# TensorE's expert loop: the first block's number kept in a register, the end read inside the block

## The chip, the cores and the metric

The kernel runs on one core of a Trainium2 chip. The metric is the device time in microseconds (us); a time is the median of some runs. Five engines run their own instruction streams and meet through semaphores: TensorE (PE, with its weight loads shown apart as PEld), VectorE (DVE), ScalarE (ACT), GpSimd (POOL) and SyncE (SP), which here only issues transfers from HBM.
## The reference, cut to what matters

One step of a streaming encoder: a mixer (an S5 branch and an mLSTM branch, merged by gates) and behind it a mixture of experts. The change touches only the mixture of experts, over 320 tokens (256 of a prompt, 64 of running streams), each sent to 4 of 32 experts:

```python
def moe(x, w_router, b_router, w_gate_up, b_gate_up, w_down, b_down):
    logits = jnp.dot(x, w_router) + b_router
    top_val, top_idx = lax.top_k(logits, TOP_K)          # 4 of 32
    gates = jax.nn.softmax(top_val, axis=-1)
    ...                                                  # tokens sorted by expert, padded to blocks
    def expert_block(args):
        xb, e = args
        gu = jnp.dot(xb, w_gate_up[e]) + b_gate_up[e]    # 1024 -> 2048
        g = jnp.minimum(gu[:, :D_FF], SWIGLU_LIMIT)
        up = jnp.clip(gu[:, D_FF:], -SWIGLU_LIMIT, SWIGLU_LIMIT)
        hdn = (up + 1.0) * (g * jax.nn.sigmoid(SWIGLU_ALPHA * g))
        return jnp.dot(hdn, w_down[e]) + b_down[e]       # 1024 -> 1024
    ...                                                  # rows back to their tokens, weighted by gates
```

All weights are float32: 8 MB of w_gate_up and 4 MB of w_down for each expert.

## The kernel before, in words

**Two parts.** Until about 336 us of the profiled execution the kernel does the mixer, the router and the tables of the experts. From there to about 1258 us it goes through the experts, and behind that it normalises and stores the output.

**Blocks.** The tokens of an expert are taken in blocks of 64 slots. How many blocks each expert has depends on the data, so the kernel counts them on the chip: `cum` holds 33 integers in SBUF, and expert e owns the blocks `cum[e]` to `cum[e+1]`, at least one each. With this input there are 32 blocks, one an expert. VectorE writes `cum` (lines 1779 to 1784) and then raises the semaphore `cum_ready` (line 1785). Right behind that it writes the columns of the first block, `x_columns(0)` (line 1789), which raises `xe_ready`.

**The weights' ring.** An expert's 12 MB are loaded as 6 chunks of 2 MB, four of w_gate_up (c = 0 to 3) and two of w_down, by SyncE on one queue, into a ring of 8 places (line 386). The six chunks of expert 0 and the first two of expert 1 are issued before or shortly after the tables are done. From the third chunk of expert 1 on, SyncE issues a chunk only when TensorE has done with the one that lies in its place: TensorE raises `chunks_used` by one at the end of each chunk's matmuls, and SyncE waits for a number of these.

**TensorE's loop.** The outer loop (line 958) has 8 turns of 4 experts; the body of each of the four is written out. `expert(turn_, r)` reads two numbers out of `cum` into registers (lines 905 and 906, each with a check of its bounds behind it) and then loops over the blocks g between them (line 907). A block is, in this order: wait for `gu_read` and `xe_ready`; chunks c = 0 to 3 of w_gate_up (line 916, 16 float32 matmul records a chunk), and behind each of c = 0, 1 and 2 a `combine` (line 897), which waits for `added`, raised by VectorE's add of the result of the combine before (line 1797); in c = 3 the bias (line 925); transposes (line 497), the gather of the next block's columns (line 883), again transposes, the bias of the down projection (line 942), and two chunks of w_down (line 955). Ahead of the whole loop stands a wait for `cum_ready` (line 902), since the register loads need `cum`.

**Other engines.** DVE, ACT, POOL and SP have loops of their own over the same experts and read the same two numbers; the change leaves them as they are.

Of the kernel before, what the change touches and what calls it, by code (L numbers as in the profile page):

```python
# [28 lines left out]
NE, TOPK, FF = 32, 4, 1024  # L29
FK = FF // P  # L30
SLOT = 64
MAXB = -(-T // SLOT)
# [55 lines left out]
def hybrid_stream_step(nc, a, out):  # L88

    with ExitStack() as ctx:  # L90
        def sb(name, shape, dt=F32):
            return ctx.enter_context(nc.sbuf_tensor(name, shape, dt))
# [3 lines left out]
        def S(name):  # L96
            if name not in sems:
                sems[name] = ctx.enter_context(nc.semaphore(name))
            return sems[name]
# [34 lines left out]
        cum = sb("cum", [1, NE + 1], I32)  # L134
# [43 lines left out]
        r = Space(ring)  # L178
# [119 lines left out]
        for g in range(18):  # L298
            c = 256 * g if g < 10 else GATE0 + 2 * H + 256 * (g - 10)
# [69 lines left out]
        def slot(r, c):  # L369

            return (r * CHUNKS + c) % RING

        def loads(turn_, r, c):

            return turn_ * (TURN * CHUNKS // RING) + (r * CHUNKS + c) // RING + 1
# [118 lines left out]
        def _(pe):  # L494
            def turn(dst, src, n):

                return pe.transpose(dst, src, ident[0:n, 0:n])  # L497
# [380 lines left out]
            def gather(need):  # L878

                pe.wait_ge(S("p_ready"), need)  # L880
                for k in range(DK):
                    for n, (q, i) in enumerate(PARTS):
                        mm = pe.matmul(psum[:, XB, k * SLOT:(k + 1) * SLOT], parts[:, q, i, k * P:(k + 1) * P], pb[:, i, :],  # L883
                                       start=(n == 0), stop=(n == len(PARTS) - 1))
                mm.then_inc(S("gathered"), 1)

            def combine(g, i):

                t0, n = TILES[i]
                if i == 0:  # L890
                    pe.wait_ge(S("osb_ready"), g + 1)
                    pe.wait_ge(S("pt_ready"), g + 1)
                pe.wait_ge(S("added"), 6 * g + (2 * i + 2))
                pe.sem_inc(S("combine_go"), 1)
                for hf in range(2):
                    s64 = slice(SLOT * hf, SLOT * hf + SLOT)
                    mm = pe.matmul(psum[0:n, CB + hf, :], pt[s64, t0:t0 + n], osb[s64, :], start=True, stop=True)  # L897
                mm.then_inc(S("combined"), 1)

            pe.wait_ge(S("sel_ready"), 3)  # L900
            pe.wait_ge(S("bias_placed"), 24 * 16)
            pe.wait_ge(S("cum_ready"), 1)
            def expert(turn_, r):
                e = turn_ * TURN + r
                first = pe.value_load(cum[0:1, bass.ds(e, 1)], min_val=0, max_val=NE * MAXB)
                end = pe.value_load(cum[0:1, bass.ds(e + 1, 1)], min_val=1, max_val=NE * MAXB)
                with pe.Fori(first, end) as g:
                    pe.wait_ge(S("gu_read"), 2 * g + 2)
                    pe.wait_ge(S("xe_ready"), g + 1)
                    for c in range(GU_CHUNKS):  # L910
                        pe.wait_ge(S(f"w_landed{slot(r, c)}"), 16 * loads(turn_, r, c))
                        for k in range(2):
                            for gu in range(2):
                                for hf in range(2):
                                    base = slot(r, c) * WIDE + k * CHUNK + gu * FF + hf * 512
                                    mm = pe.matmul(psum[SLOT * hf:SLOT * hf + SLOT, GB + gu, :], xeT[:, GU_CHUNKS * k + c, :], big[:, base:base + 512],  # L916
                                                   start=(c + k == 0), stop=(c == GU_CHUNKS - 1 and k == 1), skip_group_check=True)
                                if c == GU_CHUNKS - 1 and k == 1 and gu == 0:
                                    mm.then_inc(S("gate_done"), 1)
                            if c == GU_CHUNKS - 1 and k == 0:  # L920
                                pe.wait_ge(S("csel_ready"), g + 1)
                                for gu in range(2):
                                    for hf in range(2):
                                        base = gu * FF + hf * 512
                                        pe.matmul(psum[SLOT * hf:SLOT * hf + SLOT, GB + gu, :], csel, bgu3[0:3 * NE, base:base + 512],  # L925
                                                  start=False, stop=False, skip_group_check=True)
                        mm.then_inc(S("chunks_used"), 1)
                        if c < 3:
                            combine(g, c)
                    pe.wait_ge(S("pw_ready"), g + 1)  # L930
                    for i, (t0, n) in enumerate(TILES):
                        mm = turn(psum[:, PTB, t0:t0 + n], pw[0:n, i, :], n)
                    mm.then_inc(S("pt_done"), 1)
                    gather(g + 4)
                    pe.wait_ge(S("hm_ready"), g + 1)
                    pe.wait_ge(S("lo_ready"), g + 1)
                    for m in range(4):
                        mm = turn(psum[:, (HB, UB)[m // 2], m % 2 * P:(m % 2 + 1) * P], hm[:, :, m], P)
                        if m % 2 == 1:
                            mm.then_inc(S("turned"), 1)  # L940
                    for hf in range(2):
                        mm = pe.matmul(psum[SLOT * hf:SLOT * hf + SLOT, DB, :], csel, bd3[:, hf * 512:(hf + 1) * 512],  # L942
                                       start=True, stop=False, skip_group_check=True)
                    mm.then_inc(S("csel_used"), 1)
                    for c in range(DN_CHUNKS):
                        k_down = slot(r, GU_CHUNKS + c)
                        pe.wait_ge(S(f"w_landed{k_down}"), 16 * loads(turn_, r, GU_CHUNKS + c))
                        for m in range(4):
                            if c == 0 and m == 0:
                                pe.wait_ge(S("lo_ready"), g + 2)  # L950
                            if c == 0 and m == 2:
                                pe.wait_ge(S("hi_copied"), g + 2)
                            for hf in range(2):
                                base = k_down * WIDE + m * D + hf * 512
                                mm = pe.matmul(psum[SLOT * hf:SLOT * hf + SLOT, DB, :], hT[:, m, c, :], big[:, base:base + 512],  # L955
                                               start=False, stop=(c == DN_CHUNKS - 1 and m == 3), skip_group_check=True)
                        mm.then_inc(S("chunks_used"), 1)
            with pe.Fori(0, NE // TURN) as turn_:
                for r in range(TURN):
                    expert(turn_, r)  # L960
# [17 lines left out]
        def _(act):  # L978
# [34 lines left out]
            def gate_part(_):  # L1013
                act.wait_ge(S("gate_mm"), 1)
                nc.scalar.copy(gpart, psum[:, 5, 0:T]).then_inc(S("gpart_ready"), 1)

            def gate_sum(_):
                act.wait_ge(S("gate_mm"), 2)
                act.wait_ge(S("bcol_landed"), 48)
                do(nc.scalar.activation(rows[R_IG], psum[0:H, 5, 0:T], ACT.Identity, bias=bcol[0:H, 0:1]))  # L1020
                do(nc.scalar.activation(rows[R_LF], psum[32:32 + H, 5, 0:T], ACT.Identity, bias=bcol[32:32 + H, 0:1]))
                act.sem_inc(S("gate_rows"), 1)

            def softplus(_):
                act.wait_ge(S("fabs"), 1)
                do(nc.scalar.activation(rows[R_A], rows[R_B], ACT.Exp, scale=-1.0))
                nc.scalar.activation(rows[R_AL], rows[R_A], ACT.Ln, bias=1.0).then_inc(S("softplus"), 1)
# [837 lines left out]
```

## Time and profile before

| what | value |
|---|---|
| median of 3 runs | 1271.97 us (1271.74 to 1273.61) |
| the profiled execution, its own time | 1272.08 us |
| its span, first to last instruction | 1270.4 us |
| granted TensorE clock, mean | 0.989 |
| TensorE busy | 1230.2 us, 97% |
| VectorE, GpSimd, ScalarE busy | 465.4, 242.9 and 174.7 us |
| read from HBM | 437.39 MB |

The busy time of an engine says how much of the span it had something in it. The chain of waits goes further: it starts from the last instruction and follows back, at each step, what released it. Register instructions, branches and semaphore waits have no row of their own; the time they take shows as "issue", or as the idle time ahead of the next row. Matmuls overlap and their ends are modelled, so a busy TensorE can still have slack.

### The profile page before, as it was taken

The numbers are of one execution on the slowest core, as the hardware profiler recorded it, in microseconds if no ns is written. First come the engines' busy times: TensorE is split into PE (matmuls) and PEld (weight loads), VectorE is DVE, ScalarE is ACT, GpSimd is POOL, SyncE is SP. The second block draws the span as 40 slices with busy tenths as digits, with TensorE's granted clock in tenths as the row PEclk, the third lists the DMA queues.
The fourth block names the chain that finished last, engine by engine and source line by source line (L and its number), as shares of the span: only waits on it lengthen the run. The fifth ranks groups of instructions, "written<-read, shape, count | busy, mean of one in ns | idle before, by whom it ended". The sixth has DMA issues, their size and how long they took to land.

```text
span 1270.4 us, 21490 instructions
## 1 busy us (share of the span) xinstructions
PE 1230.2 (97%) x7739; PEld 553.7 (44%) x7740; DVE 465.4 (37%) x915; ACT 174.7 (14%) x311; POOL 242.9 (19%) x438
## 2 busy tenths in 40 slices
PE   7999999999899999999999999999999999999997
PEld 4666666668533333333334333333333333333332
DVE  6667767333522332222223222222223322222224
ACT  4651105214400000000000000000000000000002
POOL 2067760000211111111111211111111121111100
PEclk9989999999799999999999999999999999999999
DMA  8323232459699999999999999999999999999994
GB/s 227 99 68 100 87 105 75 155 184 385 231 393 428 428 427 428 429 427 429 429 428 429 429 429 428 428 428 429 429 428 429 429 428 429 428 429 427 428 429 187
DMA packets 69352, 440.31 MB, mean 347 GB/s; under 512 B 13024, under 2 KB 42376, under 8 KB 44744
## 3 DMA queue, kind: packets, MB, share of 16 engines
q1 hardware_dynamic: 66952, 438.72, 83.9%
q10 hardware_dynamic: 2368, 1.15, 0.3%
q8 instruction: 21, 0.34, 0.1%
q14 instruction: 11, 0.09, 0.0%
HBM read 437.39 MB, written 1.87 MB: 346 GB/s over the span
## 4 chain that ended last, share of the span: by engine, by line
PE 68%; DMA 25%; DVE 4%; issue 1%; SPq 0%; ACT 0%; DVEq 0%; POOL 0%; ACTq 0%; POOLq 0%
DMA big<-in_w_gate_up_dram 25%; PE psum L916 23%; PE psum L519 14%; PE psum L955 13%; PE psum L897 5%; PE psum L883 4%; PE psum L497 3%; PE psum L797 3%; PE psum L531 1%; PE psum L628 1%; PE psum L925 1%; PE psum L942 1%; DMA cst<-in_consts_dram 0%; PE psum L639 0%; DVE acc L1836 0%
## 5 line engine op out<-in xcount | busy, mean ns | idle before, releaser
L916 PE MATMUL psum<-big,m 128*64 128x512 f32 x2048 | 473.6, 599 | 13.0 <-DMA big<-in_w_gate_up_dram 10.0
L1797 DVE TENSOR_TENSOR acc<-acc,psum 128x512 f32<-128x512 f32 (+1 forms) x192 | 123.1, 681 | 583.4 <-PE psum L897 583.4
L916 PEld LDWEIGHTS psum<-big,m 128*64 128x64 f32 x2048 | 137.4, 137 | 320.0 <-issue 257.2
L955 PE MATMUL psum<-big,m 128*64 128x512 f32 x1024 | 226.8, 595 | 0.0
L519 PE MATMUL psum<-big,m 128*128 128x320 f32 x576 | 167.6, 447 | 3.2 <-issue 1.9
L1353 POOL COPY m<-uT 96x64 bf16 x32 | 7.5, 235 | 662.1 <-PE psum L942 661.7
L519 PEld LDWEIGHTS psum<-big,m 128*128 128x128 f32 x576 | 109.7, 195 | 55.1 <-issue 15.7
L955 PEld LDWEIGHTS psum<-big,m 128*64 128x64 f32 x1024 | 70.7, 137 | 134.1 <-issue 127.9
L897 PE MATMUL psum<-m 64*128 64x512 f32 (+1 forms) x384 | 106.7, 632 | 0.0
L1239 ACT ACTIVATE m<-m 128x512 f32<-128x512 f32 x32 | 20.2, 630 | 561.1 <-DVE m L1810 561.1
L1362 POOL TENSOR_SCALAR m<-cst,m 128x128 f32<-128x128 f32 x96 | 75.0, 792 | 7.7 <-POOL m L1357 7.7
L883 PE MATMUL psum<-m 128*128 128x64 bf16 x2048 | 65.3, 193 | 0.0
L883 PEld LDWEIGHTS psum<-m 128*128 128x128 bf16 x2048 | 61.5, 98 | 2.2
L897 PEld LDWEIGHTS psum<-m 64*128 64x128 f32 (+1 forms) x384 | 25.5, 167 | 77.9 <-issue 77.9
L497 PE MATMUL psum<-cst,m 128*128 128x128 f32 (+1 forms) x258 | 49.6, 303 | 6.8 <-DVE m L1383 6.8
L1244 ACT ACTIVATE m<-psum 128x512 f32<-128x512 f32 x32 | 19.1, 597 | 232.6 <-PE psum L955 232.6
L497 PEld LDWEIGHTS psum<-cst,m 128*128 128x128 f32 (+1 forms) x258 | 33.5, 178 | 38.6 <-issue 38.1
L1810 DVE TENSOR_SCALAR m<-psum 128x512 f32<-128x512 f32 x32 | 22.1, 692 | 64.4 <-PE psum L916 64.4
L1347 POOL TENSOR_SCALAR m<-cst,m 128x64 bf16<-128x64 f32 x96 | 40.6, 442 | 9.2 <-POOL m L1340 9.2
L519 PE MATMUL psum<-uT,m 128*128 128x320 f32 x128 | 35.9, 435 | 1.2 <-PE psum L519 1.2
L1005 ACT ACTIVATE big<-psum 128x320 f32<-128x320 f32 x36 | 15.7, 435 | 109.6 <-PE psum L519 107.6
L519 PEld LDWEIGHTS psum<-uT,m 128*128 128x128 f32 x128 | 23.8, 190 | 12.2 <-issue 3.1
(283 smaller groups left out, 851.2 us busy)
## 6 DMA issues: line engine op xcount, KB each, us to landing
big<-in_w_gate_up_dram SPq DMA_DIRECT2D x128, 2048.0 KB, 29.4
big<-in_w_down_dram SPq DMA_DIRECT2D x64, 2048.0 KB, 31.1
m<-in_w_in_dram SPq DMA_DIRECT2D x18, 1024.0 KB, 5.2
m<-in_w_s_glu_dram SPq DMA_DIRECT2D x8, 512.0 KB, 4.3
m<-in_w_out_dram SPq DMA_DIRECT2D x3, 1024.0 KB, 5.7
acc<-in_x_prompt_dram SPq DMA_DIRECT2D x4, 512.0 KB, 5.4
m<-in_w_ml_out_dram SPq DMA_DIRECT2D x2, 1024.0 KB, 5.0
big<-in_w_out_dram SPq DMA_DIRECT2D x1, 1024.0 KB, 7.6
```

The costliest lines, as they stand in the source:

```text
L497: return pe.transpose(dst, src, ident[0:n, 0:n])
L519: mm = pe.matmul(bank(j)[:, 0:T], w[:, k, col:col + P], rhs[:, k, :], start=(k == 0), stop=(k == kk - 1))
L797: mm = pe.matmul(PJ[j % 2][at:at + n, 0:w], gS[:, k, t0:t0 + n], wo[gg][:, k, c:c + w], start=(k == 0), stop=(k == DK - 1), skip_group_che ...
L883: mm = pe.matmul(psum[:, XB, k * SLOT:(k + 1) * SLOT], parts[:, q, i, k * P:(k + 1) * P], pb[:, i, :], start=(n == 0), stop=(n == len(PART ...
L897: mm = pe.matmul(psum[0:n, CB + hf, :], pt[s64, t0:t0 + n], osb[s64, :], start=True, stop=True)
L916: mm = pe.matmul(psum[SLOT * hf:SLOT * hf + SLOT, GB + gu, :], xeT[:, GU_CHUNKS * k + c, :], big[:, base:base + 512], start=(c + k == 0), ...
L955: mm = pe.matmul(psum[SLOT * hf:SLOT * hf + SLOT, DB, :], hT[:, m, c, :], big[:, base:base + 512], start=False, stop=(c == DN_CHUNKS - 1 a ...
L1239: nc.scalar.activation(sg, gm, ACT.Sigmoid, scale=ALPHA).then_inc(S("sg_ready"), 1)
L1347: ts(pb[:, i, :], cst[:, C_SLOT:C_SLOT + SLOT], cur[:, i:i + 1], None, ALU.is_equal).then_inc(S("pool_p"), 1)
L1362: ts(pw[:, i, :], cst[:, C_SLOT:C_SLOT + P], cur[:, i:i + 1], cur[:, 3 + i:4 + i], ALU.is_equal, ALU.mult).then_inc(S("pool_pw"), 1)
L1797: v.tensor_tensor(x, x, psum[0:n, CB + hf, :], ALU.add).then_inc(S("added"), 1)
L1810: v.tensor_scalar(gm, psum[:, GB, :], LIMIT, None, ALU.min).then_inc(S("gu_read"), 1)
```

## The change

TensorE no longer reads an expert's two numbers ahead of its loop over blocks. Two registers are set up once: `first`, set to 0, and `end`. `first` goes into the loop as it stands. `end` is read from `cum[e+1]` inside the block, behind the matmuls of chunk c = 2 and ahead of the third combine, without the check of bounds; it is read again in each block of the expert. Behind the loop `end` is copied to `first` for the next expert. The wait for `cum_ready` moves from ahead of all experts to ahead of this read, in the first of the four bodies. Nothing that is computed changes.

```diff
             pe.wait_ge(S("sel_ready"), 3)
             pe.wait_ge(S("bias_placed"), 24 * 16)
-            pe.wait_ge(S("cum_ready"), 1)
+            first = pe.alloc_register("pe_first")
+            end = pe.alloc_register("pe_end")
+            pe.reg_mov(first, 0)
+
             def expert(turn_, r):
                 e = turn_ * TURN + r
-                first = pe.value_load(cum[0:1, bass.ds(e, 1)], min_val=0, max_val=NE * MAXB)
-                end = pe.value_load(cum[0:1, bass.ds(e + 1, 1)], min_val=1, max_val=NE * MAXB)
-                with pe.Fori(first, end) as g:
+                with pe.Fori(pe.snap(first, min_val=0, max_val=NE * MAXB), end) as g:
                     pe.wait_ge(S("gu_read"), 2 * g + 2)
                     pe.wait_ge(S("xe_ready"), g + 1)
...
                         mm.then_inc(S("chunks_used"), 1)
+                        if c == 2:
+                            if r == 0:
+                                pe.wait_ge(S("cum_ready"), 1)
+                            pe.reg_load(end, cum[0:1, bass.ds(e + 1, 1)])
                         if c < 3:
                             combine(g, c)
...
                         mm.then_inc(S("chunks_used"), 1)
+                pe.reg_mov(first, end)
```

TensorE's program around the entry to the experts, as built from the kernel before. L858 is the last matmul of the gather of the first block, L958 the outer loop, L905 to L907 the two loads and the loop over blocks, L909 and L911 the waits for `gu_read` and `xe_ready`, L916 the first chunk:

```order
L858 MATMUL psum<-m 128x64 x16
L958 UNCONDITIONAL_BRANCH
L958 ISA
L905 TENSOR_LOAD cum
L905 ISA x2
L906 ISA
L906 TENSOR_LOAD cum
L906 ISA x2
L907 UNCONDITIONAL_BRANCH
L907 ISA
L909 REGISTER_ALU
L911 ISA
```

And the same place after the change (the lines have moved by up to six numbers):

```order
L858 MATMUL psum<-m 128x64 x16
L964 UNCONDITIONAL_BRANCH
L964 ISA
L908 UNCONDITIONAL_BRANCH
L908 ISA
L910 REGISTER_ALU
L912 ISA
L917 MATMUL psum<-big,m 64x512 x8
```

The two loads and the five instructions around them are gone between the gather and the first matmul of the first block. Inside the block, TensorE's program between the second and the third combine, before:

```order
L916 MATMUL psum<-big,m 64x512 x8
L893 REGISTER_ALU
L897 MATMUL psum<-m 128x512 x2
L916 MATMUL psum<-big,m 64x512 x8
L893 REGISTER_ALU
L897 MATMUL psum<-m 64x512 x2
```

and after:

```order
L917 MATMUL psum<-big,m 64x512 x8
L893 REGISTER_ALU
L897 MATMUL psum<-m 128x512 x2
L917 MATMUL psum<-big,m 64x512 x8
L932 ISA
L932 TENSOR_LOAD cum
L893 REGISTER_ALU
L897 MATMUL psum<-m 64x512 x2
```

One load and one register instruction for its address came in behind the matmuls of chunk c = 2. At the boundary of two experts the same seven instructions as at the entry are gone, and one for the copy of the register came in.

## Rows read from the trace of the kernel before

**Rows 1.** The page: engine TensorE, clock and memory rate in 40 slices of the span.

```profile
PE 1230.2 (97%) x7739; PEld 553.7 (44%) x7740; DVE 465.4 (37%) x915; ACT 174.7 (14%) x311; POOL 242.9 (19%) x438
...
GB/s 227 99 68 100 87 105 75 155 184 385 231 393 428 428 427 428 429 427 429 429 428 429 429 429 428 428 428 429 429 428 429 429 428 429 428 429 427 428 429 187
```

**Rows 2.** Chain of waits, 860 to 1257 us: start, duration, what.

```profile
855.87 34.87 DMA big<-in_w_gate_up_dram
890.74 0.04 issue
890.78 1.94 PE psum L916 x8
...
1207.84 35.28 DMA big<-in_w_gate_up_dram
1243.12 0.04 issue
1243.16 1.94 PE psum L916 x8
...
1250.69 7.01 PE psum L955 x32
```

**Rows 3.** Chain of waits in the middle of the experts.

```profile
509.61 3.43 PE psum L916 x16
513.05 1.06 PE psum L897 x4
514.11 3.58 PE psum L916 x16
517.69 1.06 PE psum L897 x4
518.75 3.58 PE psum L916 x16
522.33 1.01 PE psum L897 x4
...
530.80 6.98 PE psum L955 x32
537.78 3.43 PE psum L916 x16
```

**Rows 4.** Busy time by stage: PE, PEld, DVE, ACT, POOL, clock, DMA share, GB/s.

```profile
340.00:344.00 4.00, 4.00 (x18) 1.08 (x14) 0.00 (x0) 0.00 (x0) 3.07 (x6) 0.77 0.48 203
344.00:346.00 2.00, 2.00 (x12) 0.67 (x12) 0.85 (x2) 0.00 (x0) 0.28 (x2) 1.00 0.62 115
346.00:360.00 14.00, 14.00 (x100) 4.99 (x97) 5.15 (x9) 0.63 (x1) 1.46 (x4) 1.00 0.98 380
365.00:372.00 7.00, 7.00 (x34) 2.15 (x30) 0.00 (x0) 0.60 (x1) 1.84 (x6) 1.00 0.94 358
372.00:400.00 28.00, 28.00 (x187) 10.41 (x185) 7.94 (x13) 1.61 (x3) 4.46 (x10) 1.00 1.00 426
```

**Rows 5.** SyncE's issues after the first freed place, in order of time.

```profile
344.08 0.34 SPq L386 DMA_DIRECT2D big<-in_w_gate_up_dram  x1
365.39 0.33 SPq L386 DMA_DIRECT2D big<-in_w_gate_up_dram  x1
372.25 0.33 SPq L386 DMA_DIRECT2D big<-in_w_gate_up_dram  x1
```

**Rows 6.** Chain of waits at the entry to the experts.

```profile
336.32 0.18 DVE cum L1784
336.51 0.03 issue
336.53 0.02 DVEq L1785
336.55 0.09 issue
336.64 0.70 DVE m L1789
337.34 1.64 issue
338.99 5.05 PE psum L916 x16
```

**Rows 7.** Busy time by stage around the entry, columns as in rows 4.

```profile
335.00:338.00 3.00, 1.00 (x16) 0.84 (x16) 2.54 (x12) 1.28 (x1) 0.00 (x0) 0.50 0.99 415
338.00:341.80 3.80, 2.81 (x8) 0.99 (x10) 0.65 (x3) 0.00 (x0) 2.05 (x7) 0.50 0.96 412
341.90:345.00 3.10, 3.10 (x14) 0.73 (x10) 0.00 (x0) 0.00 (x0) 2.38 (x4) 1.00 0.05 16
```

**Rows 8.** VectorE in order of time, around the second combine of a block.

```profile
514.15 1.29 DVE L1797 TENSOR_TENSOR acc<-acc,psum 128x512 f32<-128x512 f32 x2 [11.36 <-PE psum L897]
518.80 1.28 DVE L1797 TENSOR_TENSOR acc<-acc,psum 128x512 f32<-128x512 f32 x2 [3.36 <-PE psum L897]
```

**Rows 9.** TensorE's waits between 330 and 1260 us: total, times, longest.

```profile
PE psum L916 <- DMA big<-in_w_gate_up_dram: 10.0, 52, 0.2
PE psum L916 <- issue: 3.0, 1, 3.0
PE psum L858 <- DVEq L1775: 1.2, 1, 1.2
PE psum L973 <- ACT m L1244: 1.0, 1, 1.0
```

## The prediction

> **What bounds the kernel now.** I read the page first. TensorE is busy for 97% of the span, which invites the view that anything taken off TensorE shortens the kernel. The row of memory rates beside it says otherwise: from the 13th slice of 40 on it stands at 427 to 429 GB/s up to the last but one [rows 1]. Two resources look full, and only one can set the end.
>
> The chain of waits, read from its end, decides. The last thing the experts wait for is a chunk of w_gate_up, landed at 1243.12 us; behind it lies a fixed tail of TensorE, ScalarE and VectorE work. The same wait, on the same chunk of an earlier expert, ended at 890.74 [rows 2]. That is 12 experts in 352.38 us, 29.37 us each: the period of the memory. In the middle of the experts the chain is TensorE alone, and the first chunk's matmuls start at 509.61 and again at 537.78: 28.17 us, the period of TensorE [rows 3]. So TensorE needs 1.20 us less for a block than the memory. It starts with a ring of eight full places and eats that lead up; until it is gone the chain shows TensorE, although the transfers are already running back to back.
>
> So the end is: the moment from which transfers run without a gap, plus the bytes that are left, plus the tail. The view by stages shows that moment. Between 344 and 346 us the memory moves 115 GB/s, between 346 and 360 it moves 380, between 365 and 372 it moves 358, and from 372 on 426 [rows 4]. In the hungry stretch SyncE issues at 344.08, 365.39 and 372.25 (the first, fifth and seventh of seven), and the first of these comes as the first chunk's matmuls end, 338.99 + 5.05 = 344.04 [rows 5, 6]. TensorE's own pace in its first block sets when the stream gets going. Only what moves this first block moves the end; what is saved at later experts is saved from TensorE, which then waits longer for the memory.
>
> **What leaves the boundaries of the experts: nothing gained.** 31 times two register loads and their checks leave TensorE's sequencer. At the boundary before, the matmuls of L955 start at 530.80, last 6.98 and end at 537.78, where the next expert's L916 starts [rows 3]. No gap is left in which a load could be seen: the sequencer runs ahead of the array and does the loads while queued matmuls of L955 run. TensorE's waits say the same: in 930 us the only idle time on "issue" is one piece of 3.0 us [rows 9]. Cover: 6.98 us of L955. If it were not there, a gain here would still only be slack against the memory. Term: 0.
>
> **What leaves the entry: the one term.** That piece of 3.0 us is the entry. `cum` is written at 336.50, TensorE is released by `cum_ready`, and its first matmul starts at 338.99. The other thing it needs, `xe_ready`, comes with the end of L1789 at 337.34 [rows 6]. Before, both loads and the loop's set-up stand behind `cum_ready` and ahead of the wait for `xe_ready`; they outlast it by 1.64 us. After, nothing but a few register moves stands there, TensorE already waits for `xe_ready`, and the start follows L1789 by a hand-over. The rows between 336.51 and 336.64 show a semaphore and an issue of 0.13 us together [rows 6]; I take 0.15. The start moves from 338.99 to 337.49, by 1.50 us. The second condition, that chunk 0's weights are there, is no limit: they have been loaded long before.
>
> The Trainium skill, in "DMA: Bandwidth & Descriptors", section "Latency and other measured facts", puts a floor of about 600 ns under a tensor_load. By it two loads would be an estimated 1.2 us, and the gain 1.2 rather than 1.5; the trace has no row for a load alone, only the 1.64 us for what outlasts `xe_ready`, so it neither bears this out nor contradicts it.
>
> **What the clock takes of it.** TensorE's granted clock is 0.50 (1.2 GHz) up to 341.8 and 1.00 (2.4 GHz) from 341.9 on, behind some us in which the engine had little to do (0.98 of 3 us in 335 to 338) [rows 7]. The first 16 matmuls took 5.05 us at that, against 3.43 for the same in a later block [rows 3, 6]. If the clock comes back at the same moment, about 341.85, then 1.50 us more at half speed do 0.75 us of work, and the first chunk ends 0.75 us earlier. If it comes back as long after the restart as before, the whole 1.50 carries over. The rows do not tell these apart; I take the middle, 1.1 us, and keep 0.75 and 1.50 as ends.
>
> **What comes in: a load and an address instruction in each block.** They stand behind chunk c = 2's matmuls and ahead of the wait for `added` of the third combine. In the block of 509.61, VectorE's add that the second combine waits for ends at 514.15 + 1.29 = 515.44, the second combine's matmuls start at 517.69; the add that the third waits for ends at 518.80 + 1.28 = 520.08, and its matmuls start at 522.33 [rows 3, 8]. So the sequencer is let go 2.25 us ahead of the array, puts in the combine and the 16 records of chunk 2, and then stands still until 520.08 in any case. The load falls into that standing time, and 2.25 us of queued matmuls still lie behind it. Price by rows, if nothing hid it: above 0, since it cannot give time back, and at most 2.44 us, all that lay between `cum_ready` and the first matmul for two loads with checks (336.55 to 338.99) [rows 6]; half of that, 1.2 us, is nearest for one. What would queue behind it is the third combine, then chunk 3, whose `chunks_used` SyncE waits for. I take 0. The `cum_ready` wait in it is met 10 us before it is asked. The read of `cum` is repeated for an expert with more blocks; here each has one.
>
> The skill's "TensorE: Matmul & The Clock Gate", in its opening table, gives TensorE's queue a depth of 64 instructions. Chunk 2 and the combine together would fit, so by that rule too the sequencer reaches the load before the array runs dry; this trace shows the 2.25 us of lead, not the depth.
>
> **The register copy** behind each expert: one instruction in place of seven, hidden with them. 0.
>
> **Sum.** First chunk −1.1 (−0.75 to −1.50), boundaries 0, load in the block 0. All seven issues of the hungry stretch follow TensorE's first block, so they move by the same, and with them the landing at 1243.12 and the tail. The profiled execution had 1272.08 (span 1270.4 and 1.7 around it): 1271.0. The median shown is 0.11 lower, which gives 1270.9 us, −0.09%. What a measurement can tell from no change is about 0.2%, 2.5 us; the forecast lies inside it.
>
> **The rivals.**
>
> *The clock comes back with the earlier start.* Were it back before 341.85, the half-speed work would shrink too. At the extreme, no half speed at all: 1.50 + (5.05 − 3.62), where 3.62 is the 2.86 us at half speed counted half and the 2.19 us behind it whole: 2.93 us. Halfway between 1.50 and 2.93 is 2.2: 1269.8 us. For it: TensorE has work earlier, in a stretch that had little. Against: in the profiled execution the clock stayed at 0.50 for 2.8 us of unbroken matmuls before it rose [rows 7], longer than the 1.5 us that are added. Chance 0.13.
>
> *The gain is not passed on.* The last two chunks of expert 1's early ones may still be under way, or another wait, `csel_ready` or `pw_ready` from POOL, which does not start earlier, may hold the first block. For it: the memory still moves 203 GB/s in 340 to 344. Against: it falls to 115 by 344 to 346, so the queue is empty as the first place comes free [rows 4], and POOL's results are wanted only some 14 us into the block. Time 1272.0. Chance 0.12.
>
> *The load in the block is not hidden* (the other side). Mechanism: the register load has to wait for matmuls already queued, or the lead is shorter than I read, and the array stands still behind chunk 2. In the first block every us of it delays the freed places of chunks 3, 4 and 5; in later blocks up to 1.20 us goes into TensorE's slack. With 1.2 us exposed the start's gain is just used up: 1272.0. It turns slower from 1.1 us on. At 2.44 us a block would take 30.61, TensorE would be the bound throughout, and 30 blocks by 1.24 more plus 1.3 would give 1272.0 + 38.5 = 1310. Against it: the same kind of load at the boundary passes a full queue without a gap [rows 3, 9]. Chance 0.05, of which 0.03 for a visible loss.
>
> *Boundary loads were exposed after all.* It would show as a TensorE period shorter than 28.17 us; the end would stay where it is, since the memory sets it. It adds nothing to the time, 1270.9, and no chance of its own.
>
> **How the numbers follow.** Forecast (−0.75 to −1.5) 0.70, the clock rival 0.13, no gain 0.12, load exposed 0.05. Predicted time 1270.9. Range: the forecast's own 1270.4 to 1271.3, the clock rival down to 1269.1, no gain at 1272.0, and the runs of before alone spread over 1.9 us; I take 1269.4 to 1272.5. Faster by over 0.2% (under 1269.4) needs the clock rival near its extreme or a low draw: 0.09. Slower by over 0.2% needs an exposed load: 0.03. Within 0.2%: 0.88.
>
> **What would show it.** In the chain at the entry, the 1.64 us of issue behind L1789 become about 0.15, and the first L916 group starts some 1.5 us earlier against `cum`'s write. SyncE's issue of 344.08 comes 0.75 to 1.5 us earlier. The period in the middle stays at 28.17 us, at the end 29.37, and the three combines of a block stay 4.64 and 4.64 us apart. Wrong it is if the third combine comes later in the block, if transfers in 372 us and after are no longer at 426 to 429 GB/s, or if the gain is more than 3 us.

## The result

The changed kernel takes 1268.13 us (median of 9 runs, 1266.56 to 1269.27) against 1271.97 us (9 runs, 1270.11 to 1273.61): ratio 0.9974, 95% interval 0.9965 to 0.9983, so 2.2 to 4.5 us faster, 3.3 us in the middle. The forecast was 1.1 us, 1270.9, and the measured time lies under the range. The direction and the place of the gain were as forecast; its size was not.

The profiled execution of the changed kernel has a span of 1267.5 us, against 1270.4. Its chain of waits at the entry (start, duration, what), to be held against [rows 6]:

```profile
335.52 0.18 DVE cum L1790
335.70 0.03 issue
335.73 0.02 DVEq L1791
335.75 0.09 issue
335.84 0.70 DVE m L1795
336.54 0.14 issue
336.68 5.29 PE psum L917 x16
```

The 1.64 us of issue behind `x_columns` are 0.14. From `cum`'s write to the first matmul it took 338.99 − 336.50 = 2.49 us; now it is 336.68 − 335.70 = 0.98. That is 1.51 us, the 1.50 of the forecast. SyncE's issues after the first freed places, which stood at 344.08 and 365.39 [rows 5]:

```profile
342.01 0.33 SPq L386 DMA_DIRECT2D big<-in_w_gate_up_dram  x1
363.32 0.33 SPq L386 DMA_DIRECT2D big<-in_w_gate_up_dram  x1
```

Both are 2.07 us earlier: the whole first block moved as one piece. Of the 2.07 us, 0.80 lie ahead of the entry, where `cum` is written earlier; the other 1.27 lie inside the forecast's 0.75 to 1.5. In the middle of the experts the chain of waits reads as in [rows 3]:

```profile
507.54 3.43 PE psum L917 x16
510.98 1.06 PE psum L897 x4
512.03 3.58 PE psum L917 x16
515.62 1.06 PE psum L897 x4
516.68 3.58 PE psum L917 x16
520.26 1.01 PE psum L897 x4
...
535.71 3.43 PE psum L917 x16
```

The period is 535.71 − 507.54 = 28.17 us, as before, and the combines keep their distance of 4.64 us with the load between the second and the third. The last wait for weights answers to [rows 2]:

```profile
1204.96 35.28 DMA big<-in_w_gate_up_dram
1240.24 0.04 issue
1240.28 1.94 PE psum L917 x8
```

It ends 2.88 us earlier than 1243.12, and so does the span. Four pieces make this up: `cum` is written 0.80 us earlier, the entry gives 1.51, the first chunk takes 5.29 in place of 5.05 us (−0.24), and from its end to this landing pass 898.27 us in place of 899.08 (0.81). Only the second and third can be the change's own, 1.27 us together. The first and the last vary by themselves, as the profiles below show, and the medians differ by one more microsecond than these two profiles.

So three things were open: how much of the 3.3 us is the change, what makes it more than the 1.1 forecast, and whether boundary or block have a part in it.

### The profile page after: what moved, and what is told of

Read it like the earlier page. It is cut to its first block, busy times and chain, and to the rows that moved or that the text cites. A ratio compares the mean times of both kernels' runs of the same rounds, so it can differ in the third digit from the quotient of the medians.

```text
span 1267.5 us, 21323 instructions
## 1 busy us (share of the span) xinstructions
PE 1228.0 (97%) x7739; PEld 552.1 (44%) x7740; DVE 465.3 (37%) x915; ACT 174.7 (14%) x311; POOL 241.5 (19%) x438
## 4 chain that ended last, share of the span: by engine, by line
PE 69%; DMA 25%; DVE 4%; issue 1%; ACT 0%; DVEq 0%; POOL 0%; SPq 0%; ACTq 0%; POOLq 0%
DMA big<-in_w_gate_up_dram 25%; PE psum L917 23%; PE psum L519 14%; PE psum L960 13%; PE psum L897 5%; PE psum L883 4%; PE psum L497 3%; PE psum L797 3%; PE psum L531 1%; PE psum L628 1%; PE psum L926 1%; PE psum L947 1%; PE psum L639 0%; DVE acc L1842 0%; DVE m L1565 0%
```

## The experiments

Theory A: all comes from the entry, through the first block and the stream of transfers, one to one, with the clock as a second term of the same cause. Theory B: the boundaries of the experts, the code, or the stretch ahead of the experts. Each kernel was timed against the kernel before on the same chip, in five rounds, pad_matmuls in three; the kernels were spread over four chips. "Entry" is the time from the end of `cum`'s write (where marked *, from the end of `x_columns`, which VectorE writes first there) to the first matmul; "first chunk" the 16 matmuls behind it, both of one profile; "clock" the mean granted clock over the runs.

| kernel | median us | ratio to before (95%) | clock | entry | first chunk |
|---|---|---|---|---|---|
| changed kernel | 1268.13 | 0.9974 (0.9965 to 0.9983) | 0.9936 | 0.98 | 5.29 |
| aa_before | 1272.48 | 1.001 (1.000 to 1.002) | 0.9910 | 2.50 | 6.03 |
| moved_checked | 1270.58 | 0.9995 (0.9985 to 1.0005) | 0.9924 | 0.98 | 5.19 |
| entry_loads_back | 1270.19 | 0.9989 (0.9980 to 0.9999) | 0.9931 | 0.98 | 5.23 |
| entry_only | 1269.41 | 0.9988 (0.9977 to 1.0000) | 0.9931 | 0.97 | 5.06 |
| moved_again | 1269.44 | 0.9989 (0.9979 to 0.9998) | 0.9933 | 0.98 | 5.85 |
| entry_two_loads | 1271.25 | 1.0002 (0.9993 to 1.0011) | 0.9913 | 2.17 | 6.54 |
| entry_six_loads | 1314.00 | 1.0334 (1.0319 to 1.035) | 0.975 | 4.74 | 5.48 |
| columns_first | 1268.34 | 0.998 (0.9968 to 0.9992) | 0.9928 | 0.14* | 5.37 |
| bound_at_copy | 1269.57 | 0.9982 (0.9974 to 0.9991) | 0.9926 | 0.98 | 5.80 |
| bound_columns | 1268.26 | 0.9974 (0.9964 to 0.9985) | 0.9929 | 0.14* | 5.56 |
| columns_warm | 1268.79 | 0.9981 (0.9972 to 0.9990) | 0.9925 | 0.15* | 5.55 |
| columns_warm6 | 1268.49 | 0.9973 (0.9962 to 0.9985) | 0.9931 | 0.14* | 3.65 |
| bound_again | 1269.98 | 0.9983 (0.9971 to 0.9995) | 0.9929 | 0.97 | 5.49 |
| entry_four_loads | 1272.58 | 1.0005 (0.9994 to 1.0016) | 0.9907 | 3.50 | 5.59 |
| before_columns | 1273.55 | 1.0008 (0.9995 to 1.0020) | 0.9908 | 2.49 | 5.93 |
| pad_matmuls | 1327.0 | 1.0427 (1.0400 to 1.0454) | 0.971 | 0.98 | 5.76 |

**The noise: aa_before.** The kernel before against itself, no edit.

> The kernel before, unchanged, run against itself. It tells how far the stretch ahead of the experts, the clock and the landing of the last w_gate_up chunk move by themselves. Theory A (the change acts through the entry alone; the 0.8 us by which cum was written earlier in the changed kernel's profile is chance): ratio 1.000 within 0.001, cum written between 335.5 and 336.7 us, the first L916 group 2.4 to 2.5 us after that in any case. Theory B (the change moved something ahead of the experts too, by where its code lies): cum is written at 336.5 within 0.1 us again.

Ratio 1.001, at the edge of what was expected: a difference of 1.3 us without any edit. The runs of the kernel before that the four kernels of this set share reached from 1267.8 to 1274.2 us. Its profile has `cum` written at 336.68, the other one of this kernel at 336.50. The kernels with the new entry, all with the same work ahead of `cum`, had it at 334.6, 334.7, 335.7, 336.0, 336.1, 337.1 and 337.3. So the 0.80 us ahead of the entry in the first pair of profiles were chance, and so is the 0.81 behind it: from the first chunk's end to the last landing pass 898.2 us in this profile of the kernel before, 899.1 in the other, and between 897.4 and 899.0 in the kernels below (the two that lost 43 and 54 us left out).

**The boundaries and the block: moved_checked, moved_again, entry_loads_back, entry_only.** The first two are one kernel, the changed one with the check of bounds in the block, the base of some that follow:

```diff
-                            pe.reg_load(end, cum[0:1, bass.ds(e + 1, 1)])
+                            pe.reg_mov(end, pe.value_load(cum[0:1, bass.ds(e + 1, 1)], min_val=1, max_val=NE * MAXB))
```

> The changed kernel, with its load inside the block followed by the check of bounds that it had left out (two instructions more in each block). Both theories: hidden, so 1268.1 us within 1 us, ratio 0.997. If the load in the block is on the path (rival C), it is slower than the changed kernel by up to 0.3 us.

> moved_checked once more, as the common base of this set. Theory A (gain = earlier entry plus less half-speed work): 1.5 to 3 us under the kernel before, 1269 to 1270. If its first result (1270.6) was right and the changed kernel's 1268.1 owed to the missing check of bounds, 1270.6 again; if both were draws about one value, between them.

0.9995 and 0.9989: 0.6 and 1.4 us under the kernel before, and the first interval reaches over 1. The 0.997 that was expected of moved_checked did not come, with the same entry as in the changed kernel. Two instructions more in each block left the period at 28.17 us, so they are hidden, as the load is. entry_loads_back was to undo the entry alone:

```diff
+            spare = pe.alloc_register("pe_spare")
+            pe.wait_ge(S("cum_ready"), 1)
+            pe.reg_load(spare, cum[0:1, 0:1])        # four of these
             with pe.Fori(0, NE // TURN) as turn_:
```

> As moved_checked, but once, behind a wait for cum_ready and ahead of all experts, TensorE reads four numbers of cum into a spare register, which takes about as long as the two checked loads did. Boundaries and blocks stay as changed. Theory A: the start of the experts is late again by 1.2 to 2.0 us behind xe_ready and the time comes back to 1270.5 to 1272. Theory B (the gain lies in the boundaries of the experts or in the code): it stays at 1268.1 within 0.5 us.

Nobody used the four reads, and none is in the program that was built; only the wait for `cum_ready` was added. The entry stayed at 0.98 us. The run is no test of the loads, but shows that the wait alone costs nothing, since `xe_ready` comes later. In entry_only three experts of four read their two numbers ahead of the loop as before:

```diff
-                with pe.Fori(pe.snap(first, min_val=0, max_val=NE * MAXB), end) as g:
+                if r:
+                    lo = pe.value_load(cum[0:1, bass.ds(e, 1)], min_val=0, max_val=NE * MAXB)
+                    hi = pe.value_load(cum[0:1, bass.ds(e + 1, 1)], min_val=1, max_val=NE * MAXB)
+                else:
+                    lo, hi = pe.snap(first, min_val=0, max_val=NE * MAXB), end
+                with pe.Fori(lo, hi) as g:
```

> Only the first expert of each turn of four goes by the carried register and the load inside its block; the other three read both numbers ahead of their loops, as the kernel before did. So the entry is as changed, and 24 of 31 boundaries are as before. Theory A: 1268.1 within 0.7 us, the period of TensorE 28.17 us. Theory B (the boundaries are worth something): three quarters of what they are worth is lost, 1270 to 1271.

0.9988, with 24 of 31 boundaries as before and a period of 28.17 us. Its median, 1269.4, lies between what the two theories forecast for it; but it is not over that of the two kernels of the same set with all boundaries as changed (1270.6 and 1270.2). No worth of the boundaries shows, in the period or in the time; theory B falls for them.

**The entry undone, and in doses: entry_two_loads, entry_four_loads.** Checked reads at the entry, which stay in the program:

```diff
+            pe.wait_ge(S("cum_ready"), 1)
+            pe.value_load(cum[0:1, 0:1], min_val=0, max_val=NE * MAXB)
+            pe.value_load(cum[0:1, 1:2], min_val=1, max_val=NE * MAXB)      # or four, or six
             with pe.Fori(0, NE // TURN) as turn_:
```

> As moved_checked, but TensorE waits for cum_ready ahead of all experts and reads two checked numbers of cum there, as the kernel before did at this place; they are not used. Boundaries and blocks as changed. Theory A: the first L916 group starts 2.3 to 2.5 us behind the write of cum again (0.99 in moved_checked) and the time is that of the kernel before, ratio 0.999 to 1.001. Theory B (the gain is in the boundaries, the code's length or the blocks): the entry is late but the ratio stays near that of moved_again, 0.998 to 0.999.

> As bound_at_copy, with four checked reads of cum at the entry behind a wait for cum_ready; they are not used. Two such reads put the first L917 group 2.2 us behind the write of cum and six 4.75, so four should put it at 3.4 to 3.6, about 2.5 us later than without. Theory A (a delay of the first block arrives at the end one to one, and a little more by the clock): 1272 to 1273.5, ratio 1.000 to 1.0015. Theory D (the stream takes up part of it): within 1 us of bound_again.

The chain of entry_two_loads (it has the 1.33 us of issue again), and of entry_four_loads:

```profile
336.38 0.70 DVE m L1798
337.09 1.33 issue
338.42 6.54 PE psum L917 x16
```

```profile
335.88 0.70 DVE m L1800
336.58 2.66 issue
339.24 5.59 PE psum L917 x16
```

Against moved_again two loads delay the entry by 2.17 − 0.98 = 1.19 us (a little less than expected) and cost 1.8 us in the median; against bound_again four delay it by 2.53 us and cost 2.6. With two of them the gain is gone (1.0002). The medians alone carry a microsecond of chance; the profiles are sharper. From the end of the first chunk to the last landing pass 898.3 us in the mean of the five profiles with a late entry (before, aa_before, entry_two_loads, entry_four_loads, before_columns) and 898.4 in the mean of the seven with the early entry and nothing else changed ahead of it (the changed kernel, moved_checked, moved_again, entry_loads_back, entry_only, bound_at_copy, bound_again). What delays the first chunk's end arrives at the end whole, which is theory A; theory D, by which the stream takes part of it up, falls.

**The same edit with both entries: columns_first, bound_columns, before_columns.** VectorE writes the first block's columns ahead of its last two operations for `cum`:

```diff
+            x_columns(0)
             do(v.tensor_tensor_scan(cumf[:, 2, 1:], ones[0:1, 0:NE], cumf[:, (MAXB - 2) % 2, 1:], 0.0, ALU.mult, ALU.add))
             do(v.tensor_copy(cum[:, :], cumf[:, 2, :]))
             dve.sem_inc(S("cum_ready"), 1)
...
-            x_columns(0)
```

> As moved_checked, and VectorE writes the first block's columns (x_columns(0)) ahead of the last two operations that make cum, instead of behind them; TensorE no longer needs cum for its start. Theory A: VectorE's 0.45 us for these two leave the path, the first L916 group starts 0.4 to 0.5 us earlier against the gather, and the time is 0.4 to 0.6 us under moved_again. Theory B: no change against moved_again.

> As bound_at_copy, with x_columns(0) ahead of VectorE's last two operations for cum. Theory A: the first L917 group starts about 0.2 us behind x_columns, whose end comes 0.45 us earlier against the gather; 0.4 to 0.6 us under bound_at_copy.

> The kernel before, with x_columns(0) ahead of VectorE's last two operations for cum. Here TensorE's two loads still stand behind cum_ready, which now comes 0.7 to 0.75 us later. Theory A: the first L916 group still starts 2.4 to 2.5 us behind the write of cum, so 0.7 us later, and the time is 0.7 us up (ratio 1.0000 to 1.0010), where the same edit gained about 1 us with the register carried. Theory B (xe_ready or the stretch ahead decides): it gains 0.4 us or more.

The chain of bound_columns, and of before_columns:

```profile
335.24 0.70 DVE m L1791
335.94 0.14 issue
336.07 5.56 PE psum L917 x16
```

```profile
335.43 0.69 DVE m L1785
336.13 0.13 DVE cumf L1796
336.26 0.02 issue
336.28 0.18 DVE cum L1797
336.46 0.03 issue
336.49 0.03 DVEq L1798
336.52 2.43 issue
338.95 5.93 PE psum L916 x16
```

In the first, TensorE starts behind `x_columns`, and the median is 1.3 us under bound_at_copy in the same set (columns_first 1.1 us under moved_again; 0.5 were expected, and the intervals are 2 us wide). In the second the two loads still follow `cum`, now later, and nothing is gained: 1.0008. The two chains tell what TensorE waited for: `cum` is in the path behind the old entry and not behind the new one. The medians agree with it, though a microsecond each way is no more than they vary by. bound_columns has the new entry and the edit, 0.9974 against the kernel before; its interval overlaps that of bound_at_copy.

**The size: bound_at_copy, bound_again.** One kernel, timed in two sets: the changed kernel with the same number of instructions at the same places and

```diff
-                pe.reg_mov(first, end)
+                pe.reg_alu(first, end, 0, ALU.max)
```

> The changed kernel with the same instructions at the same places, but the copy behind each expert takes the greater of end and 0 in place of a plain copy. It stands for the changed kernel. Theory A (gain 1.5 us of entry plus some half-speed work, the first comparison's 3.8 us a high draw): 1.5 to 2.7 us under the kernel before, ratio 0.9979 to 0.9988, as the checked form had. Theory E (the check of bounds in the block costs what the checked form lacked of the 3.8 us): 3.3 to 4 us under, ratio 0.997.

> bound_at_copy once more, for the size of the change's gain. Theory A: 1.5 to 2.7 us under the kernel before, ratio 0.9979 to 0.9988, granted clock 0.992 to 0.994 in the mean of its runs, against 0.991 of the kernel before. If the first comparison's 3.3 to 3.8 us is the true size: ratio 0.997.

0.9982 and 0.9983: 2.3 and 2.2 us, with intervals of 1.1 to 3.3 and 0.6 to 3.7 us. Both lie at the weaker edge of the first comparison's interval. The mean ratio of all seven kernels with this entry, the first comparison among them, is 0.9986: 1.8 us. The 68 runs of the six others alone, against the runs of the kernel before in their four sets, give 1.8 us as well, with a 95% interval of 1.4 to 2.3. So the first comparison, on 9 runs of each, was a high draw about some 2 us. Theory E, by which the missing check of bounds makes the difference, falls as far as it forecast 0.997 here; a few tenths of a microsecond for the check are not excluded.

**The clock.** In the four kernels with a late entry and sound code (aa_before, entry_two_loads, entry_four_loads, before_columns) the clock's mean is 0.9907 to 0.9913, and in the four sets of the kernel before that they were compared with, 27 to 33 runs each, 0.9908 to 0.9912. In all eleven with the early entry it is 0.9924 to 0.9936. Time at half speed is 2 × (1 − clock) × the span: 0.991 means 23 us, 0.993 means 18. The profile of the changed kernel, around the entry (columns as in [rows 4]):

```profile
335.00:338.00 3.00, 1.52 (x8) 0.58 (x7) 2.49 (x11) 1.28 (x1) 0.20 (x1) 0.50 0.97 388
338.00:340.00 2.00, 2.00 (x6) 0.49 (x4) 0.00 (x0) 0.00 (x0) 1.39 (x4) 0.50 1.07 459
340.10:345.00 4.90, 4.90 (x24) 1.49 (x22) 1.28 (x2) 0.00 (x0) 2.79 (x6) 1.00 0.54 145
```

The clock came back by 340.1, against 341.9 before [rows 7]. Over the profiles, it came back between 338.8 and 342.7 us in the seven kernels with the early entry and nothing else changed ahead of it (mean 340.5), and between 341.9 and 344.3 in the five with a late one (mean 343.4). It had fallen at 331.3 and 331.1 us in the mean, so it is the return that differs, by 2.9 us. The first chunk's start differs by 2.0 us between the same two groups (336.9 and 339.0); that the return moves by more than the start is not clear of the spread. The first chunk took 5.06 to 5.85 us in the seven, mean 5.42, and 5.05 to 6.54 in the five, mean 5.83: some 0.4 us less, again within the spread. Could it be brought back earlier still? TensorE multiplied idle data in its gaps, two and two times, or three and three:

```diff
+            def warm(n):
+                for _ in range(n):
+                    pe.matmul(psum[:, UB, :], parts[:, 0, 0, 0:P], parts[:, 0, 0, 0:512], start=True, stop=True, skip_group_check=True)
...
             mm.then_inc(S("ranks"), 1)
+            warm(2)
...
             gather_tiles((2,)).then_inc(S("gathered"), 1)
+            warm(2)
```

> As bound_columns, and TensorE multiplies idle data into a free bank in its gaps ahead of the entry, two matmuls of 512 columns behind the counts and two behind the gather, so that it is not idle there. If the half-speed work of the first chunk is what makes the gain larger and smaller from run to run (theory A), the first chunk's 16 matmuls take 3.6 to 4.5 us instead of 5.0 to 5.8 and the time is 0.5 to 1.5 us under bound_columns. If the clock does not come back for so little work, no gain, or a loss of up to 0.4 us where the extra matmuls delay the first chunk.

> The same with three and three extra matmuls. Theory A: the clock comes back at least as early, but the last of them may delay the start by up to 0.4 us: within 0.5 us of columns_warm. Its code is 12 instructions longer ahead of the loop; if the loop's place in the code store decides (as entry_six_loads suggests, with 1.4 MB of instruction fetches in place of 0.34), it may lose 40 us at one blow, and the fetches in the profile will show it.

0.9981 and 0.9973, against 0.9974 without. In the profile of columns_warm6 the clock was back at 334.2 us, ahead of the first chunk, which took 3.65 us, full speed; in that of columns_warm it was back at 338.8 and the chunk took 5.55. But it had also fallen earlier in the first, at 327.4 against 332.0. No gain shows in the medians, nor in the mean clock (0.9931 and 0.9925, against 0.9929). One profile of each can't tell whether the matmuls or the moment did it: this stays inconclusive.

**The step of 43 us: entry_six_loads, pad_matmuls.** Six checked reads at the entry should have cost some 4 us:

> The same with six checked reads at the entry. Theory A: the first L916 group starts 5.0 to 5.6 us behind the write of cum, some 4.3 us later than in moved_again, and the time is up by the same or a little more, since more of the first chunk runs at half speed: 1273.5 to 1275, ratio 1.0015 to 1.003. Theory D (the stream of transfers takes up a delay of the first block): less than half of the 4.3 us arrives at the end.

The entry was late by 3.76 us, where 4.3 had been expected, and the kernel lost 43 us against the one before. Its page:

```profile
q8 instruction: 84, 1.38, 0.4%
```

84 fetches of instructions, where the kernel before has 21, the changed one 20 and entry_four_loads 20. Was it the late entry or the longer code? pad_matmuls has the early entry and 16 tiny matmuls, 32 instructions, in a gap ahead of the loop:

```diff
             mm.then_inc(S("ranks"), 1)
+            for _ in range(16):
+                pe.matmul(psum[:, UB, 0:16], parts[:, 0, 0, 0:P], parts[:, 0, 0, 0:16], start=True, stop=True, skip_group_check=True)
```

> bound_at_copy with 16 idle matmuls of 16 columns put into TensorE's gap behind the counts: 32 more instructions ahead of the expert loop, 0.8 us of work where TensorE waits 1.2 us. It tells the place of the loop in the code store from the late entry in entry_six_loads. If the place decides, instruction fetches go from 20 of 16 KB to over 80, TensorE stands still at every fourth expert for some 6 us, and the time is about 1310. If entry_six_loads lost its 43 us to the late entry, this kernel stays at 1269 to 1270.

It was 54 us slower (some 40 were expected), with 84 fetches too. Its waits of TensorE, and its chain behind the fourth expert:

```profile
PE psum L922 <- issue: 50.9, 14, 5.0
```

```profile
445.36 6.98 PE psum L965 x32
452.34 2.45 issue
454.79 0.64 PE psum L922
455.43 4.53 issue
459.96 5.89 PE psum L922 x15
```

Where the outer loop jumps back, once in four experts, TensorE stands still twice and takes the next chunk at half speed again. Seven jumps, 14 waits, 50.9 us. So the early entry doesn't save a kernel from it: more code ahead of the loop is enough, with the loop itself unchanged. entry_six_loads can't be used for the slope.

## Why the prediction was right and wrong

- **What bounds the kernel**: right. The period of TensorE stayed at 28.17 us and the memory's at 29.37 in every kernel but the two that lost 43 and 54 us, and a delay put at the entry came out at the end whole.
- **Boundaries 0**: right, as far as it was tested (24 of 31 in entry_only, and the unchanged period).
- **Entry 1.50 us**: right; 1.51 in the profile, and entries of 0.97 or 0.98 us in the six other kernels with this entry.
- **Load in the block 0, register copy 0**: right; the combines keep their 4.64 us, and the checked form costs nothing in the period.
- **What the clock takes of it**: this step failed. It took 0.4 us off the 1.50, as the middle between a clock that returns at the same moment (0.75) and one that returns as long after the start as before (1.50). For the first pair of profiles that was good: the first chunk ends 1.27 us earlier against `cum`. But the working rested on one profile of the kernel before, whose first chunk, 5.05 us, was the shortest of the five with a late entry. Over all profiles the clock came back 2.9 us earlier, and the first chunk was some 0.4 us shorter, not longer. Added to the 1.51 of the entry this makes 1.9 us, and the ratios of the seven kernels with this entry make 1.8 in the mean. The term should have been some 0.3 to 0.7 us on top of the 1.50 in place of 0.4 off it. That the gain lies above the forecast's 1.1 is shown by the pooled interval, 1.4 to 2.3 us; that the term is above 0 is not, as the interval holds 1.5. This was the first rival, at 0.13: its direction was right, its chance too small. (The step's 0.98 of 3 us is 1.00 in the row.)
- **The range**: it failed too. It took the spread of three runs, 1.9 us, for the spread of the kernel. With 9 to 33 runs of the kernel before it is 3.5 to 7.9 us, and aa_before lies 0.8 us above its own kernel in the median. A gain of some 2 us would have given about 1270, inside the range. The measured 1268.13 is under the forecast's 1270.9 by 2.8 us: 0.7 to 1.2 of these are the clock term, the larger part is the luck of the first comparison.
- **No gain passed on, load not hidden**: both excluded, the first by the landing that follows the first chunk, the second by the unmoved combines. The side on which the experiments turned slow was one that no rival named: code ahead of the loop.

Open stays why the mean clock differs by as much as 5 us of half-speed time for 1.5 us of earlier start. The profiles show 3 of these 5 at the entry, not where the rest lies; and how much of the gain is clock is worked out as a difference and from first chunks of single profiles, not measured by itself.

## What to carry to other kernels

When a stream of transfers runs without a gap from some moment to the end, find what sets this moment: here 1.5 us of register loads ahead of the first block arrived at the end whole, and for the pairs like it at the experts' boundaries no worth showed. A register that is needed late should not be read ahead of work that doesn't need it; and where TensorE is short of work before a restart, expect the clock to come back with the start, and read it from several profiles, since one is not typical. A forecast of a microsecond or two needs a range from the spread of many runs, not of three. Before adding instructions to a program with a long loop, note the number of instruction fetches in the profile, and look at it again after.

## What the runs showed of the hardware

More code ahead of TensorE's loop cost 43 and 54 us here, in one step. The two kernels with some 12 instructions more than the changed one's ahead of it (entry_four_loads, columns_warm6) kept 20 fetches; with 18 more there and 8 in the loop's bodies (entry_six_loads), or 32 more there (pad_matmuls), there were 84, of 1.38 MB / 84 = 16 KB each, and in pad_matmuls 2.45 and 4.53 us of standstill at a jump back. The Trainium skill, in "Runtime: NRT & Kernel Launch", section "Instruction fetch mechanics", says that TensorE's store holds 128 KiB, is refilled in blocks of 16 KiB, and that a taken branch to a target outside the current window of two blocks forces a fetch. The 16 KB blocks agree with the traces. The window of two blocks does not: in the kernel before, six fetches fall between 336 and 440 us, in the first turn of the loop, and none of the q8 queue between 440 and 1250, although the loop jumps back seven times there. That the body just fits into the store while it lies on few enough blocks, and does not with one more, would explain the step, but no run here measured the store's size.

The other surprise was the clock's share: in the mean over the runs, 5 us less at half speed with a start 1.5 us earlier.
